# Four slots for weights and seven places for hi halves, in place of five and five

### What is the reference?

```python
h = rmsnorm(x, mix_pre_g); proj = h @ w_in                  # 2048 x 7168
a = silu(layernorm(conv31(a_val * sigmoid(a_gate))));  y_a = a @ w_a_out
mixed = per-group (trailing mean - token) @ pool_w;    y_b = (mixed * pool_scale) @ w_b_out
merged = sigmoid(g_a) * y_a + sigmoid(g_b) * y_b
x = x + rmsnorm(merged @ w_o, mix_post_g)
up = conv3(rmsnorm(x, ffn_pre_g) @ w_up)                    # 2048 x 11264
x = x + rmsnorm((gelu(u_gate) * u_val) @ w_down, ffn_post_g)
x = x + rmsnorm((p @ w_ple) * sigmoid(x @ w_ple_gate), ple_post_g)
```

### What was edited?

One constant goes from five to four, the other from five to seven. A slot of `raw` has 16 KB in each partition and a place of `hi` 8 KB, so both together keep their size. The index of each slot and place, and the waits for them, follow from the two constants.

```diff
-RAW_SLOTS = 5
-HI_SLOTS = 5
+RAW_SLOTS = 4
+HI_SLOTS = 7
```

### What did one profiled run look like?

The page is one execution under the profiler, slowest core; times in us unless marked ns, Lnnn a source line. Parts: engine busy times, 40 slices in busy tenths (PEclk is TensorE's granted clock), DMA queues, the critical chain, the costliest instruction groups (busy, mean ns, idle before and its releaser), DMA issues. The chain is left out here.

```text
span 759.7 us, 7579 instructions; the slowest of 8 cores (757.6 to 759.7 us)
## 1 busy us (share of the span) xinstructions
PE 681.0 (90%) x2826; PEld 409.4 (54%) x2826; DVE 631.4 (83%) x668; ACT 566.8 (75%) x651; POOL 16.3 (2%) x27
## 2 busy tenths in 40 slices
PE   1999999999999998999897989798979797978986
PEld 1666554534545555555554655455545454655556
DVE  2778889689879988899878797879797888887896
ACT  2867999775897877988767676767776677776884
POOL 0000000000000000400000000000000000000001
PEclk9999999999999999999999999999999999999987
DMA  9999999999999999999999999999999999999991
GB/s 283 340 342 342 341 342 341 338 346 343 346 341 347 345 341 339 345 342 336 346 345 344 346 339 344 345 340 341 343 346 343 342 345 344 345 339 338 342 320 50
DMA packets 20052, 253.13 MB, mean 333 GB/s; under 512 B 2312, under 2 KB 2312, under 8 KB 4272
## 3 DMA queue, kind: packets, MB, share of 16 engines
q1 hardware_dynamic: 19536, 251.67, 96.6%
q10 hardware_dynamic: 304, 0.60, 0.3%
q0 software_dynamic: 176, 0.38, 0.2%
HBM read 252.12 MB, written 0.52 MB: 333 GB/s over the span
## 5 line engine op out<-in xcount | busy, mean ns | idle before, releaser
L1137 DVE TENSOR_TENSOR low<-raw,hi 128x2048 fp32r<-128x2048 f32 (+1 forms) x230 | 513.9, 2259 | 95.4 <-ACT hi L822 93.8
L822 ACT ACTIVATE hi<-raw 128x2048 fp32r<-128x2048 f32 (+1 forms) x230 | 426.0, 1882 | 101.2 <-DMA raw<-w_up 48.0
L488 PE MATMUL ps<-hi,x_hi 128*66 128x512 f32 x348 | 142.5, 410 | 0.0
L490 PE MATMUL ps<-hi,x_lo 128*66 128x512 f32 x348 | 140.7, 404 | 0.0
L488 PE MATMUL ps<-low,x_hi 128*66 128x512 f32 x348 | 95.1, 395 | 2.5 <-DVE low L1137 2.5
L488 PE MATMUL ps<-hi,xg_hi 128*66 128x512 f32 (+1 forms) x224 | 90.4, 403 | 4.7 <-ACT hi L822 4.4
L490 PE MATMUL ps<-hi,xg_lo 128*66 128x512 f32 (+1 forms) x224 | 89.0, 397 | 0.0
L658 PE MATMUL ps<-low,f_st 128*128 128x512 f32 x176 | 57.2, 451 | 33.8 <-DVE low L1137 33.5
L488 PE MATMUL ps<-low,xg_hi 128*66 128x512 f32 (+1 forms) x224 | 62.4, 400 | 6.4 <-DVE low L1137 5.8
L488 PEld LDWEIGHTS ps<-hi,x_hi 128*66 128x66 f32 x348 | 49.4, 142 | 34.5 <-issue 3.7
L488 PEld LDWEIGHTS ps<-low,x_hi 128*66 128x66 f32 x348 | 47.1, 137 | 38.2 <-DVE low L1137 6.6
(11 more groups left out here) (169 smaller groups left out, 512.1 us busy)
## 6 DMA issues: line engine op xcount, KB each, us to landing
raw<-w_up SPq DMA_DIRECT2D x44, 2048.0 KB, 21.1
raw<-w_in SPq DMA_DIRECT2D x28, 2048.0 KB, 22.0
raw<-w_down SPq DMA_DIRECT2D x22, 2048.0 KB, 20.5
raw<-w_o SPq DMA_DIRECT2D x8, 2048.0 KB, 17.5
raw<-w_ple_gate SPq DMA_DIRECT2D x10, 1024.0 KB, 19.3
raw<-w_b_out SPq DMA_DIRECT2D x4, 2048.0 KB, 18.5
raw<-w_a_out SPq DMA_DIRECT2D x4, 2048.0 KB, 17.8
raw<-w_ple_gate SPq DMA_DIRECT2D x8, 512.0 KB, 19.6
```

The costliest lines, as they stand in the source:

```text
L488: mm = pe.matmul(o, x_hi[:, first + k, 0:rows], cols, start=is_hi and first + k == 0, stop=not is_hi and first + k == chunks - 1)
L490: pe.matmul(o, x_lo[:, first + k, 0:rows], cols, start=False, stop=False)
L822: f(hi[:, q % HI_SLOTS, a:b], raw[:, u % RAW_SLOTS, h * HALF + a:h * HALF + b], ACT.Copy).then_inc(hi_ready, 1)
L1137: dve.tensor_tensor(low[:, u % RAW_SLOTS, part], raw[:, u % RAW_SLOTS, part], as_f32(hi[:, q % HI_SLOTS, a:b]), ALU.subtract).then_inc(lo_ ...
```

### How fast was the old version?

| | before |
|---|---|
| median of 3 runs | 762.99 us (762.32 to 764.25) |
| profiled execution, its own time | 761.53 us |
| its span, slowest core | 759.7 us |
| PE busy | 681.0 us (90%) |
| DVE busy | 631.4 us (83%) |
| ACT busy | 566.8 us (75%) |
| read from HBM | 252.12 MB, 333 GB/s over the span |

### What was predicted before the run?

The prediction took the stream of weights to bound the kernel and summed 763.0 + 0 - 0 us, with a little risk from lost slack. It forecast 763.3 us, with a range of 760.5 to 769.5 us.

### What happened to the run time?

The edit cost 0.56% of the run time.

The kernel with four slots and seven places takes 767.09 us (median of 9 runs, 764.78 to 771.73) against 762.99 us before (9 runs, 761.13 to 764.25). The ratio is 1.0056, with a 95% interval of 1.0040 to 1.0072: slower by 0.56%, or 0.0056 x 763 = 4.3 us. The profiled execution took 764.78 us, with a span of 763.0 us on its slowest core.

The account below looks back on a forecast made before the run.

Parts of the forecast that it names:

- allowance for lost slack: Whole kernel: a little risk from lost slack, added to the sum; the range reached up to 769.5 us.
- the sum itself: Whole kernel: 763.0 + 0 - 0 us, so neither loss nor gain from the change.
- The stream of weights bounds the kernel: Whole kernel until the last two slices: transfer engines full in almost every slice, at about 342 GB/s.
- the shortest time from issue to landing: Weight queue with four slots: round of 24.5 us less at worst 14.8 us of holding a slot leaves 9.7 us.
- The 15.9 us: Late stage before the change: lowest time from issue to landing, giving a slot held at worst 14.8 us.
- The forecast of the median: Weight queue with four slots: round of 24.5 us, slot held about 10.2 us, 14.3 us left in the queue.
- the 6.1 us of one unit: Weight stream: one 2 MB unit at 342 GB/s; queue times above it let the next request go out in time.
- a mean round of 30.7 us: Weight slots before the change: with five slots, each comes round every 5 x 6.1 = 30.7 us.
- The queue is not empty at the start: Kernel start: fifth unit requested at 25.8 us instead of near 2 us, before the fourth lands near 31.6 us.
- The two more places for hi: ScalarE's splits: waited only 1.9 us, once, for a place, so gain at most about 1.9 us.
- The strongest way to the other side: Between stages, VectorE and TensorE late: slots held longer, some four stages each empty the queue for 2 us, 771 us.

### Why the time came out in the upper part of the range and not at "no change"

The main cause of the 0.56% is the slot given up: with four slots the queue of weight transfers runs thin in two stretches, after TensorE's long stall at the start of `w_up` and from the pooling to the last gates. With the request of one unit after the stall held back as four slots hold it, and everything else as before, the kernel was slower by 0.42% (interval 0.15 to 0.70%). With thirteen requests from the pooling to the last gates held back alone, it was slower by 0.24% (0.04 to 0.45%). With every request held back but those of both stretches and of the units between them, the ratio was 1.0008 (0.9992 to 1.0024). The forecast range held the measured time only by its allowance for lost slack; the sum itself put the loss at nothing.

- **The stream of weights bounds the kernel.** This was right, and more strictly than said. When the one request after the stall was held back for 5.6 us more, the still time of the transfer engines grew by 5.6 us (2.77 to 8.37 us), and the kernel went from 0.42% to 1.32% above before. Nothing downstream took it in.
- **With four slots the shortest time from issue to landing of a 2 MB unit is 9.7 us.** The shortest measured was 9.6 us, at the request of 308.8 us, but the agreement is luck. The 15.9 us that it was worked out from is that of a 1 MB half of a unit near the end, and in that stage the shortest after is 7.7 us; the 9.6 us come from the stall, at a unit that took 21.7 us before. The forecast of the median was sound: 14.3 us, and 14.6 us measured.
- **That is above the 6.1 us of one unit, so the next request goes out before the one ahead has landed, and nothing is lost.** This is the step that failed: it put at nothing the time that a request needs before its first packet moves, and it took all 16 engines to be at work until a unit lands. At the stall, the request of unit 49 did go out before the unit ahead had landed, by 1.7 us on the profiled core and 2.2 us in the median. Yet the transfer engines stood still for 2.3 us near it (median of the cores, 300 to 330 us). Only 0.2 us of that lies before the request, when 4 of the 16 engines had finished their part of unit 48. Another 1.1 us lies between it and the next request, which went out with 3.1 us left, and 0.5 us behind that one (medians again, so they need not add up). With the request held back by one use more, so that all engines had stopped, the first packet started 0.9 to 2.3 us after the issue. And the engines do not finish together: they were done with unit 48 on average 0.5 us after the request, and the last of them 2.2 us after it. The Trainium skill, in "DMA: Bandwidth & Descriptors", section "Why a DMA increments its semaphore by 16 and not by 1", says that a DMA "runs on up to 16 SDMA engines that finish independently". The trace agrees: the first and the last part of unit 48 landed 3.0 us apart after the change and 6.0 us apart before.
- **The stages were judged by a mean round of 30.7 us.** The round is the mean over the whole kernel. Between the uses of two units, 13.0 us passed at the stall with four slots and 11.6 us with five (medians of the cores), not 6.1 us. The stall itself is not made by the change: in the kernel before on another chip it was 13.7 us. The trace of before would have told it. With four slots unit 49 waits for the use of unit 45, at 307.2 us there, and the unit ahead of it lands at 310.2 us (both medians of the cores), which leaves 3.0 us.
- **The queue is not empty at the start.** Right: the fifth unit went out with 7.5 us left in the median, and its landing moved by 0.4 us. The landings it was read from were too early: the prediction has the fourth and the fifth unit before at 31.6 and 37.7 us, the trace at 34.1 and 40.4 us, because the fifth was requested at 4.3 us and not near 2 us.
- **The two more places for hi bring at most 1.9 us.** No gain was shown. ScalarE's wait for a place was 1.9 us before and 4.5 us after, and with five places and all requests held back the ratio was 1.0068 (1.0055 to 1.0082), beside 1.0056 (1.0040 to 1.0072) of the change.
- **The strongest way to the other side: four stages that each leave the queue empty for 2 us, 771 us.** This was the mechanism, in two stages instead of four: one truly dry for about 2.3 us, one thin, with transfers at 334 GB/s against 343 from 170 to 230 us and about 0.5 us of still time (under 0.1 us before), medians of the cores. It had the lesser chance (0.27 for slower by over 0.3%, 0.65 for within 0.3%); the measured 767.09 us is half of that way.

How the 4.3 us divide between the two stretches is known only roughly: the stall is worth 3.2 us by itself, and 1.8 us where it is taken out of a kernel that has both. In the trace after the change, the mean of the 16 parts of a unit lands 1.5 us later than before ahead of the stall (unit 48) and 4.9 us later behind it (unit 52).

### What carries over to other kernels?

When a buffer of a stream that sets the time is given up, do not take the mean round or the shortest time from issue to landing. For each request, subtract the moment at which its slot will now come free from the landing of the transfer ahead, above all right after a stall of the consumer. What is left must cover the start of the new request (0.9 to 2.3 us here) and the time by which the first engines are done before the last (3 us here after the change). In this kernel 6 us or more (a whole unit) left at the issue cost nothing measurable. A stretch that thinned to 4 to 5 us cost about 0.2% of the time, and 2 us at one request about 0.2 to 0.4%, and no later stage gave it back.

### What did the runs show of the hardware that was not expected?

The 16 transfer engines drift apart while the queue is long, and come together when it runs dry. Before, the first and last part of a unit landed 2.4 us apart at unit 0, 6.0 us at unit 48 and 8.0 us at unit 108 (median of the cores). With four slots the distance was 3.0 us at unit 48, fell to 0.85 us at unit 49, right after the dry spell, and was 4.5 us at unit 108.

After a dry spell the rate does not come back at once. From 322 to 332 us after the change, the transfer engines were busy all the time and moved 321 GB/s, against 344 GB/s before (median of the cores). With the one request after the stall held back it was 297 GB/s, against 338 GB/s of before on a chip on which the kernel takes the same time. Why the rate stays low is not shown.

A request takes time to start. Where all 16 engines stood still at its issue, the first packet started 0.9 us later on the cores 1, 3, 5 and 7 and 2.2 to 2.3 us later on the cores 0, 2, 4 and 6 (one execution).
